# w_out and the dense FFN of a two-layer trunk: 512-column products for the high half of the weights

**Profile.** The page is one execution under the profiler, slowest core; times in us unless marked ns, Lnnn a source line. Parts: engine busy times, 40 slices in busy tenths (PEclk is TensorE's granted clock), DMA queues, the critical chain, the costliest instruction groups (busy, mean ns, idle before and its releaser), DMA issues.

```text
span 1367.0 us, 25320 instructions
## 1 busy us (share of the span) xinstructions
PE 1349.4 (99%) x9782; PEld 1304.9 (95%) x9782; DVE 1126.8 (82%) x1527; ACT 754.5 (55%) x837; POOL 3.4 (0%) x10
## 2 busy tenths in 40 slices
PE   8999999999999999999999999989999999999997
PEld 8998999999999999999899999989999999999996
DVE  5999988987676655599999898768888889789796
ACT  6534445565554444543444647446666666666664
POOL 0000000000000000000000000000000000000000
PEclk9999999999999999999999999989999999999998
DMA  7666444555465555466645455637888888888870
GB/s 257 201 189 192 159 141 150 177 169 182 155 205 182 184 185 185 141 198 188 199 139 152 150 177 181 218 141 263 347 317 315 331 322 330 315 338 332 336 277 31
DMA packets 57106, 295.67 MB, mean 216 GB/s; under 512 B 6336, under 2 KB 6464, under 8 KB 44608
## 3 DMA queue, kind: packets, MB, share of 16 engines
q1 hardware_dynamic: 57024, 294.51, 62.6%
HBM read 293.44 MB, written 1.05 MB: 215 GB/s over the span
## 4 chain that ended last, share of the span: by engine, by line
PE 96%; DVE 2%; ACT 1%; DMA 1%; issue 0%; SPq 0%; DVEq 0%; ACTq 0%
PE pa L1152 15%; PE pa L1156 15%; PE pa L1153 15%; PE pa L1475 9%; PE pa L1281 6%; PE pa L1457 6%; PE pa L1458 6%; PE pa L1461 6%; PE pb L1156 2%; PE pb L1153 2%; PE pb L1152 2%; PE pb L1432 1%; PE pb L1431 1%; PE pb L1304 1%; PE pb L1291 1%; PE pb L1503 1%
## 5 line engine op out<-in xcount | busy, mean ns | idle before, releaser
L390 ACT CAST whi<-raw 128x1024 fp32r<-128x1024 f32 x290 | 302.6, 1047 | 309.2 <-PE pa L1156 223.7
L669 DVE TENSOR_TENSOR wlo<-raw,whi 128x1024 fp32r<-128x1024 f32 x290 | 353.8, 1221 | 97.4 <-ACT whi L390 94.6
L973 DVE TENSOR_TENSOR blo<-braw,bhi 128x3072 fp32r<-128x3072 f32 (+1 forms) x98 | 301.3, 3093 | 38.4 <-ACT bhi L591 38.1
L591 ACT CAST bhi<-braw 128x3072 fp32r<-128x3072 f32 (+1 forms) x98 | 251.2, 2564 | 33.1 <-PE pa L1461 33.1
L681 DVE SCALAR_TENSOR_TENSOR cv<-up,con,cv 128x256 f32<-128x256 f32 x480 | 200.7, 478 | 0.0
L1152 PE MATMUL pa<-hnh,whi 128*128 128x256 f32 x768 | 189.9, 285 | 0.0
L1153 PE MATMUL pa<-hnl,whi 128*128 128x256 f32 x768 | 188.3, 283 | 0.0
L1457 PE MATMUL pa<-bhi,xgh 128*128 128x384 f32 (+1 forms) x512 | 163.6, 329 | 2.2 <-DVE xgl L1072 2.2
L1458 PE MATMUL pa<-bhi,xgl 128*128 128x384 f32 (+1 forms) x512 | 161.0, 324 | 0.0
L1153 PEld LDWEIGHTS pa<-hnl,whi 128*128 128x128 f32 x768 | 147.4, 192 | 0.0
L1152 PEld LDWEIGHTS pa<-hnh,whi 128*128 128x128 f32 x768 | 147.3, 192 | 0.0
(11 more groups left out here) (234 smaller groups left out, 2384.2 us busy)
## 6 DMA issues: line engine op xcount, KB each, us to landing
raw<-wts SPq DMA_DIRECT2D x290, 512.0 KB, 3.6
braw<-big SPq DMA_DIRECT2D x72, 1536.0 KB, 7.4
braw<-last_group SPq DMA_DIRECT2D x24, 1024.0 KB, 4.9
con<-consts SPq DMA_DIRECT2D x1, 1752.0 KB, 12.3
x<-xt SPq DMA_DIRECT2D x4, 256.0 KB, 6.2
out<-yout SPq DMA_DIRECT2D x4, 256.0 KB, 2.3
con<-consts SPq DMA_DIRECT2D x1, 137.5 KB, 2.5
```

What stands on the lines that cost most here:

```text
L390: nc.scalar.copy(whi[:, u % RING, :], raw[:, u % RING, :]).then_inc(hi_done, 1)
L591: nc.scalar.copy(bhi[:, j % BSPLIT, 0:w], braw[:, j % BRAW, 0:w]).then_inc(hi_done, 1)
L669: nc.vector.tensor_tensor(wlo[:, u % RING, :], raw[:, u % RING, :], whi[:, u % RING, :].bitcast(F32), ALU.subtract).then_inc(lo_done, 1)
L973: nc.vector.tensor_tensor(blo[:, j % BSPLIT, 0:w], braw[:, j % BRAW, 0:w], bhi[:, j % BSPLIT, 0:w].bitcast(F32), ALU.subtract).then_inc(lo ...
```

**Starting point.**

| what | before |
|---|---|
| time, median of 3 | 1368.12 us |
| profiled execution, its own time | 1368.85 us |
| its span | 1367.0 us |
| TensorE busy | 1349.4 us (99%), 9782 products |
| VectorE busy | 1126.8 us (82%) |
| ScalarE busy | 754.5 us (55%) |
| mean granted TensorE clock | 0.991 of full speed |
| DMA, mean over the span | 216 GB/s |
| chain of waits that ended last, share by engine | PE 96%, DVE 2%, ACT 1%, DMA 1% |
| first FFN stage, 376 to 486 us: TensorE, VectorE, ScalarE busy | 110.00, 75.24, 53.49 of 110 us |
| second FFN stage, 486 to 549 us: the same | 63.00, 35.26, 30.17 of 63 us |
| w_out of layer 0, 340 to 356 us: the same | 16.00, 12.83, 11.28 of 16 us |
| DMA share in these three stretches | 0.61, 0.58, 0.56 |

**Computes.**

```python
    merged = g_a * branch_ret + g_b * branch_conv
    return merged @ w_out                                  # D x D, both layers
...
def swiglu(h, w1, w3, w2):
    return (jax.nn.silu(h @ w1) * (h @ w3)) @ w2           # D x 2816, D x 2816, 2816 x D
...
    for i in range(DEPTH):
        x = x + mixer(x, ...)
        hn = rmsnorm(x, ffn_norm[i])
        j = i // 2
        if i % 2 == 0:
            x = x + swiglu(hn, dense_w1[j], dense_w3[j], dense_w2[j])
        else:
            x = x + moe(hn, moe_router[j], moe_w1[j], moe_w3[j], moe_w2[j])
```

**Change tried.** High and low activation halves of a chunk now lie side by side (`ohl`, `mhl`, `fhhl`, each `[P, chunks, 2, T]`), and in w_out and both FFN stages one product of 512 columns takes the high weight tile against both. The product with the low half thus lands in columns 256 to 511 of the PSUM bank, and the two results are summed as they leave PSUM: in w_out and the second FFN stage by a second addition to `x`; in the first FFN stage by a ScalarE copy of the low result (`flow`) and a VectorE addition (`fsum`), ahead of the scaling. A pair of units of the first FFN stage now takes two banks where it took one. The low weights are multiplied by the high half as before, in 256 columns. The products of the other projections are unchanged.

```diff
@@ -154,13 +154,11 @@
         itl = sb("itl", [P, 2, 3, P], F32R)
         small = sb("small", [P, 256])
         invb = sb("invb", [P, T])
-        oh = sb("oh", [P, KC, T], F32R, over="q")
-        ol = sb("ol", [P, KC, T], F32R, over="k")
         uh = sb("uh", [P, KC, T], F32R, over="q")
         ul = sb("ul", [P, KC, T], F32R, over="k")
         rl = sb("rl", [P, VC, T], F32R, over="v")
-        mh = sb("mh", [P, KC, T], F32R, over="g")
-        ml = sb("ml", [P, KC, T], F32R, over="g", skip=4 * KC * T)
+        mhl = sb("mhl", [P, KC, 2, T], F32R, over="g")
+        mh, ml = mhl[:, :, 0, :], mhl[:, :, 1, :]
         gated = sb("gated", [P, KC, T], F32, over="rsq")
         sig = sb("sig", [P, 2, T], F32, over="rh")
         root = sb("root", [P, T], F32, over="mtmp")
@@ -182,10 +180,16 @@
 
             places[first + "+"] = (places[first][0], size)
             return first + "+"
+        o_room = across("q", 8 * KC * T)
+        assert places["q"][0] + 8 * KC * T <= places["k"][0] + places["k"][1]
+        ohl = sb("ohl", [P, KC, 2, T], F32R, over=o_room)
+        oh, ol = ohl[:, :, 0, :], ohl[:, :, 1, :]
         f_room = across("v", 8 * DENSE_CHUNKS * T)
         assert places["v"][0] + 8 * DENSE_CHUNKS * T <= places["g"][0] + places["g"][1]
-        fhh = sb("fhh", [P, DENSE_CHUNKS, T], F32R, over=f_room)
-        fhl = sb("fhl", [P, DENSE_CHUNKS, T], F32R, over=f_room, skip=4 * DENSE_CHUNKS * T)
+        fhhl = sb("fhhl", [P, DENSE_CHUNKS, 2, T], F32R, over=f_room)
+        fhh, fhl = fhhl[:, :, 0, :], fhhl[:, :, 1, :]
+        fsum = sb("fsum", [P, 2, T], F32, over="mgb")
+        flow = sb("flow", [P, 2, T], F32, over="mgb", skip=8 * T)
         split_room = across("hnh", 2 * 4 * BSPLIT * BIG)
         assert places["hnh"][0] + places[split_room][1] <= places["q"][0]
         bhi = sb("bhi", [P, BSPLIT, BIG], F32R, over=split_room)
@@ -265,7 +269,7 @@
 
         gated_done, mstep, mh_done, ml_done = sem("gated_done"), sem("mstep"), sem("mh_done"), sem("ml_done")
 
-        fab_done = sem("fab_done")
+        fab_done, fsum_done, flow_done, x_half = sem("fab_done"), sem("fsum_done"), sem("flow_done"), sem("x_half")
         fs_done, f32_done, fh_done, fl_done = sem("fs_done"), sem("f32_done"), sem("fh_done"), sem("fl_done")
         blanded = [sem(f"blanded{i}") for i in range(BRAW)]
 
@@ -558,9 +562,15 @@
                     nc.scalar.copy(fhh[:, f, :], f32_[:, f % 2, :]).then_inc(fh_done, 1)
 
                 for f in range(F):
+                    if f:
+                        act.wait_ge(fsum_done, 2 * f)
+                    act.wait_ge(unit_done, U + 2 * f + 1)
+                    nc.scalar.copy(flow[:, 0, :], pa[2 * f % 4][:, T:2 * T]).then_inc(flow_done, 1)
                     split_hi(U + 2 * f + 4)
                     if f:
                         inner_hi(f - 1)
+                    act.wait_ge(unit_done, U + 2 * f + 2)
+                    nc.scalar.copy(flow[:, 1, :], pa[(2 * f + 1) % 4][:, T:2 * T]).then_inc(flow_done, 1)
                     if f < F - 1:
                         split_hi(U + 2 * f + 5)
                     if f == 0:
@@ -697,7 +707,9 @@
             def add_column(n, c, units):
 
                 dve.wait_ge(unit_done, units)
-                nc.vector.tensor_tensor(x[:, c, :], pb[c % 4][:, 0:T], x[:, c, :], ALU.add).then_inc(x_done, 1)
+                nc.vector.tensor_tensor(x[:, c, :], pb[c % 4][:, 0:T], x[:, c, :], ALU.add).then_inc(x_half, 1)
+                dve.wait_ge(x_half, 8 * (n - 1) + c + 1)
+                nc.vector.tensor_tensor(x[:, c, :], pb[c % 4][:, T:2 * T], x[:, c, :], ALU.add).then_inc(x_done, 1)
 
             def inverse(n):
 
@@ -934,12 +946,19 @@
                     if f == 0:
                         inverse(1)
                         split_lo(U + 5)
+                    else:
+                        dve.wait_ge(fab_done, f)
+                    for w in range(2):
+                        dve.wait_ge(flow_done, 2 * f + w + 1)
+                        nc.vector.tensor_tensor(fsum[:, w, :], pa[(2 * f + w) % 4][:, 0:T], flow[:, w, :],
+                                                ALU.add).then_inc(fsum_done, 1)
+                    if f == 0:
                         dve.wait_ge(invb_done, 2)
                     if f >= 2:
                         dve.wait_ge(fs_done, f - 1)
-                    dve.wait_ge(unit_done, U + 2 * f + 2)
-                    nc.vector.tensor_tensor(fab[:, f % 2, :].rearrange("p (o t) -> p o t", o=2),
-                                            pa[f % 4][:, :].rearrange("p (o t) -> p o t", o=2),
+                        dve.wait_ge(f32_done, f - 1)
+                    dve.wait_ge(fsum_done, 2 * f + 2)
+                    nc.vector.tensor_tensor(fab[:, f % 2, :].rearrange("p (o t) -> p o t", o=2), fsum[:, :, :],
                                             invb[:, :].rearrange("p (o t) -> p o t", o=1).broadcast_to([P, 2, T]),
                                             ALU.mult).then_inc(fab_done, 1)
                     if f:
@@ -1139,7 +1158,12 @@
         def _(pe):
             mm = nc.tensor.matmul
 
-            def tiles(u, dst, xh, xl, first, last, made=None):
+            def side(hl, i):
+
+                return hl[:, i, :, :].rearrange("p o t -> p (o t)")
+
+            def tiles(u, dst, xh, xl, first, last, made=None, both=None):
+
 
 
 
@@ -1149,11 +1173,14 @@
                     if made is not None:
                         made(i)
                     w = whi[:, s, i * P:(i + 1) * P]
+                    if both is not None:
+                        mm(dst(i), w, both(i), start=first(i), stop=False, skip_group_check=True)
+                        continue
                     mm(dst(i), w, xh(i), start=first(i), stop=False, skip_group_check=True)
                     mm(dst(i), w, xl(i), start=False, stop=False, skip_group_check=True)
                 pe.wait_ge(lo_done, u + 1)
                 for i in range(8):
-                    ins = mm(dst(i), wlo[:, s, i * P:(i + 1) * P], xh(i), start=False, stop=last(i),
+                    ins = mm(dst(i)[:, 0:T], wlo[:, s, i * P:(i + 1) * P], xh(i), start=False, stop=last(i),
                              skip_group_check=True)
                 ins.then_inc(unit_done, 1)
 
@@ -1161,6 +1188,26 @@
 
                 tiles(u, lambda i: dst, lambda i: ah[:, k0 + i, :], lambda i: al[:, k0 + i, :],
                       first=lambda i: first and i == 0, last=lambda i: last and i == 7, made=made)
+
+            def project_side(u, bank, hl, made=None):
+
+                tiles(u, lambda i: bank[:, :], lambda i: hl[:, i, 0, :], None, first=lambda i: i == 0,
+                      last=lambda i: i == 7, made=made, both=lambda i: side(hl, i))
+
+            def two_side(u, banks, hl, made):
+
+                for j, i in [(j, i) for j in range(2) for i in range(KC - 1)] + [(j, KC - 1) for j in range(2)]:
+                    if i == 0:
+                        pe.wait_ge(hi_done, u + j + 1)
+                    made(i)
+                    mm(banks[j][:, :], whi[:, (u + j) % RING, i * P:(i + 1) * P], side(hl, i), start=i == 0, stop=False,
+                       skip_group_check=True)
+                for j in range(2):
+                    pe.wait_ge(lo_done, u + j + 1)
+                    for i in range(KC):
+                        ins = mm(banks[j][:, 0:T], wlo[:, (u + j) % RING, i * P:(i + 1) * P], hl[:, i, 0, :], start=False,
+                                 stop=i == KC - 1, skip_group_check=True)
+                    ins.then_inc(unit_done, 1)
 
             def two(u, dst, ah, al, made, late=1):
 
@@ -1360,23 +1407,23 @@
                             pe.wait_ge(gated_done, 8 * l + c + 5)
                         project(u, pa[c % 4][:, 0:T], uh, ul)
                     elif c == 0:
-                        two(u, ((pb[0], 0), (pb[1], 0)), mh, ml, merged)
+                        two_side(u, pb[0:2], mhl, merged)
                     elif c > 1:
                         if c >= 4:
                             pe.wait_ge(x_done, 16 * l + c - 3)
-                        project(u, pb[c % 4][:, 0:T], mh, ml)
+                        project_side(u, pb[c % 4], mhl)
 
             def ffn():
                 U, F = MIXER_UNITS, DENSE_CHUNKS
 
-                two(U, ((pa[0], 0), (pa[0], T)), oh, ol, opened(1))
+                two_side(U, pa[0:2], ohl, opened(1))
                 for f in range(1, F):
-                    if f >= 4:
-                        pe.wait_ge(fab_done, f - 3)
-                    project(U + 2 * f, pa[f % 4][:, 0:T], oh, ol)
+                    if f >= 2:
+                        pe.wait_ge(fsum_done, 2 * f - 2)
+                    project_side(U + 2 * f, pa[2 * f % 4], ohl)
                     if f == 1:
                         stat(1, pb[0])
-                    project(U + 2 * f + 1, pa[f % 4][:, T:2 * T], oh, ol)
+                    project_side(U + 2 * f + 1, pa[(2 * f + 1) % 4], ohl)
                     if f == 1:
```

(6 more changed lines are left out.)

**Predicted.** TensorE was taken to bound all three changed stages, busy without a gap; 1368.1 - 6.5 (products) + 0.5 (exposed addition) + 0.3 (VectorE allowance) = 1362.4, taken as 1363.0 us, range 1360.3 to 1366.2.

**Outcome.** New time over old: 0.9954, so close to no change.

The changed kernel takes 1360.68 us (median of 7 runs, 1359.62 to 1365.57), the kernel before 1367.62 us in the same comparison: a ratio of 0.9954 with a 95% interval of 0.9942 to 0.9967, or 6.9 us less. The profiled execution took 1360.59 us, its span is 1358.8 us.

What follows compares the result with a forecast made beforehand.

Steps and rivals of the forecast that it cites:

- Product rate: w_out and both FFN stages: 512-column product every 0.230 us against 2 x 0.120; 0.08 us a unit, 82 units, about 6.5 us gained.
- its weight load and fixed part: In the changed stages, one of two instructions goes with these; the number of columns stays the same.
- The sums on the way out: Second additions hidden behind TensorE in layer 0's w_out and the FFN; exposed before layer 1's norm, about +0.5 us.
- VectorE in layer 0's w_out: Tightest place: VectorE goes from 80% to nearly 100% of a unit, for eight units only; 0.3 us allowed.
- Rounding up: Sum of 1362.4 taken as 1363.0 us, since some 512-column starts elsewhere stand nearer 0.232 us.
- the 1368.1 used: Time in us of the kernel before, from which the forecast's sum starts.

**Why the prediction was right.**

**The main cause.** The change makes the kernel 6.9 us faster (1367.62 to 1360.68 us, ratio 0.9954, 0.9942 to 0.9967) because TensorE sets the time of w_out and of both FFN stages (it waited for nothing there, before or after), and one 512-column product holds it for 0.230 us where two of 256 columns with the same weight tile hold it for 0.240. A unit went from 2.88 to 2.795 us, 82 units gave 7.0 us. With each wide product cut in two again, and all else of the change kept, the unit was back at 2.88 us and the router was reached 7.0 us later.

**Product rate: right, a little small.** The forecast took 0.08 us a unit, 6.5 us in all, from the 512-column products of the V projection. The trace has 0.085 us, 7.0 us. Stage by stage the trace gives 0.7 us for w_out of layer 0, 3.8 us for the first FFN stage, 1.8 us for the second and 0.8 us for w_out of layer 1.

**What the pair's 10 ns are made of.** The forecast named "its weight load and fixed part" together. With the weights of the second product cut from 128 to 64 columns in the kernel before, the pair took 7 ns less and the kernel 1355.96 us beside 1368.02; with 32 columns it was no more in the trace (62.0 us for the second FFN stage, 61.9 with 64 columns, 63.2 before), at 1354.76 us beside 1369.01 (two of the four runs with 64 columns had a lower mean clock, 0.987, and lie 4 to 5 us above the other two; those with 32 didn't). So about 7 ns of a pair go as soon as the second weight tile is 64 columns wide, though all products and streamed columns stay. Whether they are part of the 10 ns that the wide product saves, and whether it is the narrower load or the smaller output that frees them, no run separates.

Two more kinds of product in the changed kernel's trace bear on this (timeline of TensorE, full clock, a 128-column weight tile for each product). First the norm's sums, 16 products of a single column, with the start of what follows them; then the gather of the router, 128 columns each:

```profile
363.67 1.84 PE L1267 MATMUL pb<-con,xsum 128*128 128x1 f32 x16
365.38 2.08 PE L1177 MATMUL pa<-ohl,whi 128*128 128x512 f32 x8
```

```profile
908.26 0.27 PE L1478 MATMUL pb<-sel,hth 128*128 128x128 f32 x1
...
910.38 0.27 PE L1479 MATMUL pb<-sel,htl 128*128 128x128 f32 x1
```

The 16 took 1.71 us, 0.107 us each, with next to nothing to stream; the 128-column products came every 0.112 us (19 starts in 2.12 us), where 256 columns take 0.120. So a floor of 0.107 us a product holds that the streaming doesn't set. That it is the load of 128 weight columns is an inference from these rows, not shown by a run; the profile draws each load as 187 to 193 ns, longer than the distance from one to the next, so its drawn length doesn't give the rate. The Trainium skill, "TensorE: Matmul & The Clock Gate", section "LDWEIGHTS (loading the stationary operand)", puts a load at the number of weight columns over 1.2 GHz, which for 128 is an estimate of 107 ns, as measured here; at the lower clock level, where 128-column products came every 0.213 us, the trace doesn't follow it.

But that floor alone doesn't explain what a pair loses. Above their columns at 2.4 GHz (0.107, 0.160 and 0.213 us) products of 256 columns take 13 ns more (0.120), those of 384 columns in the experts' stage 13 (0.173, ten starts in the lines below), and those of 512 take 17 (0.230), though the longer two leave the floor far behind. So each product carries 13 to 17 ns beside its columns, and one wide product in place of two saves the difference, 2 x 13 less 17, which is the 10 ns within rounding. What this part consists of stays open.

```profile
930.62 0.33 PE L1504 MATMUL pa<-bhi,xgh 128*128 128x384 f32 x1
...
932.35 0.33 PE L1504 MATMUL pa<-bhi,xgh 128*128 128x384 f32 x1
```

The Trainium skill, "TensorE: Matmul & The Clock Gate", section "Back-to-back issue gap", puts products of 512 columns at about 216 ns from start to start in isolation and at about 131 ns in a stream of loads and products; this stream has 230 ns, more than either, and the measurement decides.

**The sums on the way out: right.** The forecast had them hidden but for 0.5 us ahead of the router. The trace has the last two additions start at 886.9 and 887.4 us, and the lead over the kernel before shrinks there by 0.4 us. In the first FFN stage VectorE rose from 68% to 83% (forecast 85%) and TensorE waited for nothing. With all the sums left out the kernel took 1361.66 us, no less than with them: there TensorE waited 1.25 us for a bank that the early sum had freed, and came 1.5 us later. Up to the router that execution lost 1.1 us to the changed kernel's, so the sums themselves cost about 0.4 us.

**VectorE in layer 0's w_out: an allowance that wasn't needed.** The forecast set 0.3 us aside, as VectorE would be nearly full there. It was (15.50 of 16 us), but it did a column in 2.66 or 2.32 us in turn, below the unit's 2.795, and TensorE waited for nothing (timeline of VectorE, the first addition of three columns):

```profile
340.45 0.42 DVE L710 TENSOR_TENSOR x<-pb,x 128x256 f32<-128x256 f32 x1
...
343.11 0.42 DVE L710 TENSOR_TENSOR x<-pb,x 128x256 f32<-128x256 f32 x1
...
345.43 0.42 DVE L710 TENSOR_TENSOR x<-pb,x 128x256 f32<-128x256 f32 x1
```

**Rounding up: wrong.** "Some 512-column starts elsewhere stand nearer 0.232 us" added 0.6 us; they came every 0.230 here. With 7.0 for the products, 0.4 for the exposed addition and nothing for these two allowances the sum is 6.6 us, 1361.5 from the 1368.1 used, where 1363.0 was forecast. Another 0.5 us is the start of the sum: the kernel before took 1367.62 us in the comparison, not 1368.1. The last 0.3 us are within the spread of the runs. So the measured 1360.68 us lies inside the range of 1360.3 to 1366.2, but only 0.4 us above its lower end: a gain of 5.1 us was forecast and 6.9 came.

**What to carry to other kernels.**

Where TensorE is the limit and the same weight tile meets two operands, lay them side by side and issue one 512-column product: the columns are the same, the saving is one tile load and instruction in two (10 ns of 240 here), and the price is a sum on the way out, free here as long as VectorE's whole period per unit stayed under TensorE's and other products covered the last column. A product costs more than its columns even where its weight load is drawn under other products (13 to 17 ns here), so count products as well as columns. Empty a PSUM bank with whatever doesn't need the late operand, and compare executions stage by stage, since a spell at the lower clock can be worth half of this gain.

**What the runs showed of the hardware that wasn't expected.**

- Taking only 64 of 128 rows in most of the low-activation products cost a factor of 2.24, with less data and less work: products of 64 and of 128 rows in turn started 0.31 us apart at the full clock, where products that all have 128 rows start 0.120 us apart, and then the clock fell to half (mean 0.614), with TensorE drawn busy throughout, and they started 0.51 us apart.
- Cutting the weight tile to 64 or to 32 columns saved the same, about 7 ns a pair.
- Sixteen products of one column each, with a 128-column weight tile each, came no closer than 0.107 us.
- At the lower clock level the start-up's 256-column products came every 0.213 us, which is 256 columns at 1.2 GHz with nothing over it; at the higher level 0.120 us is 13 ns more than 256 columns at 2.4 GHz. The gather's 128-column products show both levels too: 0.213 us in the changed kernel with its wide products cut in two, 0.112 us in the changed kernel.
- A longer spell at half clock costs about 3 us: with the wide products cut in two, the six runs with a mean clock of 0.987 to 0.989 took 1371.4 to 1371.9 us, the four at 0.992 or 0.993 took 1367.85 to 1369.25 us. In the one of the six that was profiled it lay behind the router. The Trainium skill, "TensorE: Matmul & The Clock Gate", section "What's actually happening", says that how many products run at the lower clock varies from run to run; the start-up here agrees, 0.79 in one execution and 1.00 in another of the same code between 8 and 16 us.
